# State-space masks: exponents on ScalarE, causal zero in the C-B products, six of sixteen mask products on VectorE

## The edit

ScalarE makes the exponents itself, as relu of (column minus row), four instructions for each head, in pairs of heads ahead of their two exponentials; the exponential then takes the negative of that. Nothing is added above the diagonal any more, where the relu gives zero or more and the exponential at most one; instead `cb` is made twice, once for each direction, as its product with the 0/1 mask of that direction. Of the sixteen mask products of a group, VectorE makes six (heads 5 and 7 of the first direction; 1, 3, 5 and 7 of the second), GpSimd the other ten. VectorE's order of work in a group is written anew around that.

```diff
--- before.py
+++ after.py
@@ -174,7 +174,7 @@
         xdt = alloc(TL, GW)
         E0 = alloc(HPG // 2, T)
         cb_mem = top[0]
-        cb = alloc(TL, P)
+        cb0 = alloc(TL, P)
         NM = 4
         mm = [alloc(TL, P) for _ in range(NM)]
         row_exps = mm[NM - 1].rearrange("p t l -> p (t l)")[0:2 * SH, :]
@@ -200,9 +200,9 @@
         yT = alloc(SI // P, T)
         dtT = yT[0:2 * SH, 4:6, :].rearrange("p a b -> p (a b)")[:, 0:NT]
         rrow = alloc(T)
+        cb = [cb0, rrow.rearrange("p (t l) -> p t l", t=TL)]
         ssum = alloc(T)
         d_col = small[:, 0:SI // P]
-        shut = [tmpd[0].rearrange("p t h -> p (t h)")[:, 0:P].bitcast(BF16)[:, d * P:(d + 1) * P] for d in range(2)]
         assert RAW % 2 == 0
         E = [E0, view(raw_mem, (4, RAW))[:, :, LAT:LAT + T]]
 
@@ -434,6 +434,14 @@
         Z_BEHIND = (2, 1, 1, 0)
 
 
+        BY_VECTOR = ((0, 5), (0, 7), (1, 1), (1, 3), (1, 5), (1, 7))
+
+        def masked(n, by_vector):
+
+            whole, rest = divmod(n, 2 * HPG)
+            mine = [divmod(i, HPG) in BY_VECTOR for i in range(2 * HPG)]
+            return whole * mine.count(by_vector) + mine[:rest].count(by_vector)
+
         one = lambda *banks: tuple((b, b + 1) for b in banks)
         ANY = (0, 8)
         FIRST_BANKS = ([ANY] * 4, [(ANY, ANY)] * 3, (ANY, ANY), ANY)
@@ -847,7 +855,9 @@
 
                     n = (g * 2 + d) * HPG + 2 * b
                     pe.wait_ge(S_("xdt_ready"), (g * 2 + d) * 4 + b + 1)
-                    pe.wait_ge(S_("M_ready"), n + 2)
+                    pe.wait_ge(S_("M_ready"), masked(n + 2, False))
+                    if masked(n + 2, True):
+                        pe.wait_ge(S_("M_masked"), masked(n + 2, True))
                     for c in range(TL):
                         for h in range(2):
                             ins = mmul(yb[h * SHD:(h + 1) * SHD, b * T + c * P:b * T + (c + 1) * P],
@@ -1590,11 +1600,33 @@
                     act.wait_ge(S_("decay_rows_out"), 16)
                     spread(0, 0)
                 spread(g, 1)
+                def exponents(d, h):
+
+                    n = (g * 2 + d) * HPG + h
+                    at = d * SH + g * HPG + h
+                    key = ("R", g, d, h)
+                    act.wait_ge(*is_full(key))
+                    if n >= NM:
+                        before, o = divmod((n - NM) // 2, HPG)
+                        if o == HPG - 1:
+                            act.wait_ge(*is_full(("y", before)))
+                        else:
+                            act.wait_ge(S_("M_used"), before * (HPG - 1) + o + 1)
+                    if n == NM - 1:
+                        act.wait_ge(S_("decay_rows_out"), 16)
+                    for c in range(TL):
+                        ins = run(mm[n % NM][:, c, :], bank(key)[:, c * P:(c + 1) * P], ACT.Relu,
+                                  scale=-1.0, bias=acs[:, TC + c, at:at + 1])
+                    ins.then_inc(is_free(key)[0], 1)
+
                 for d in range(2):
                     for h in range(HPG):
                         n = (g * 2 + d) * HPG + h
+                        if h % 2 == 0:
+                            exponents(d, h)
+                            exponents(d, h + 1)
                         act.wait_ge(*is_free(("R", g, d, h)))
-                        run(mm[n % NM], mm[n % NM], ACT.Exp).then_inc(S_("decay_ready"), 1)
+                        run(mm[n % NM], mm[n % NM], ACT.Exp, scale=-1.0).then_inc(S_("decay_ready"), 1)
                         if d and g < SG - 1 and h == 3:
                             spread(g + 1, 0)
                     if d == 0:
@@ -2090,8 +2122,6 @@
             r4 = res.rearrange("p t (d h) -> p t d h", d=2)
 
             dve.wait_ge(S_("consts_in"), 16 * 3)
-            for d in range(2):
-                v.tensor_scalar(shut[d], mask[d], -1.0, 1e30, ALU.add, ALU.mult)
             step(v.tensor_copy(identb, ident))
             step(v.tensor_copy(selb[0:3 * SH, :], self_[0:3 * SH, :]))
             step(v.tensor_copy(acs3[:, :, :, 0, :], lat))
@@ -2134,8 +2164,12 @@
                 dve.wait_ge(*is_full(key))
                 if g:
 
-                    dve.wait_ge(S_("M_ready"), g * 2 * HPG)
-                v.tensor_copy(cb, bank(key)[:, :].rearrange("p (c l) -> p c l", c=TL)).then_inc(is_free(key)[0], 1)
+                    dve.wait_ge(S_("M_ready"), masked(g * 2 * HPG, False))
+                    dve.wait_ge(S_("M_masked"), masked(g * 2 * HPG, True))
+                for d in range(2):
+                    ins = v.tensor_tensor(cb[d], bank(key)[:, :].rearrange("p (c l) -> p c l", c=TL),
+                                          mask[d].unsqueeze(1).to_broadcast([P, TL, P]), ALU.mult)
+                ins.then_inc(is_free(key)[0], 1)
                 conv(g, "x", 2)
                 z_name = "z%d" % g
                 sum_in(z_name, 0)
@@ -2172,24 +2206,11 @@
                     ins.then_inc(is_free(key)[0], 1)
                     dve.wait_ge(*is_free(key))
 
-                def exponents(d, h):
+                def mask_decay(d, h):
 
                     n = (g * 2 + d) * HPG + h
-                    at = d * SH + g * HPG + h
-                    key = ("R", g, d, h)
-                    dve.wait_ge(*is_full(key))
-                    if n >= NM:
-                        before, o = divmod((n - NM) // 2, HPG)
-                        if o == HPG - 1:
-                            dve.wait_ge(*is_full(("y", before)))
-                        else:
-                            dve.wait_ge(S_("M_used"), before * (HPG - 1) + o + 1)
-                    if n == NM - 1:
-                        dve.wait_ge(S_("decay_rows_out"), 16)
-                    for c in range(TL):
-                        ins = v.scalar_tensor_tensor(mm[n % NM][:, c, :], bank(key)[:, c * P:(c + 1) * P],
-                                                     acs[:, TC + c, at:at + 1], shut[d], ALU.subtract, ALU.add)
-                    ins.then_inc(is_free(key)[0], 1)
+                    dve.wait_ge(S_("decay_ready"), n + 1)
+                    v.tensor_tensor(mm[n % NM], mm[n % NM], cb[d], ALU.mult).then_inc(S_("M_masked"), 1)
 
                 def finish(b):
 
@@ -2207,12 +2228,8 @@
                     dve.wait_ge(S_("z_gated"), 2 * g + 1 + b // 2)
                     v.tensor_tensor(y, y, sz[:, b, :], ALU.mult).then_inc(S_("yz_ready"), 1)
 
-                exponents(0, 0)
-                exponents(0, 1)
                 dve.wait_ge(S_("y_started"), (g + 1) * 4)
                 state_added(0, 1)
-                exponents(0, 2)
-                exponents(0, 3)
                 for i in range(2, 6):
                     if i < 5:
                         state_added(0, i)
@@ -2230,24 +2247,19 @@
                 c22_out(z_name, z_tmp, z_tmp[2])
                 for i in range(2, 5):
                     off_scaled(1, i)
-                    if i > 2:
-                        exponents(0, 2 * i - 1)
                     state_added(1, i)
                     off_added(1, i)
-                    exponents(i // 4, 2 * i % 8)
+                    if i > 2:
+                        mask_decay(0, 2 * i - 1)
                 c21_out(z_name, z_tmp, z_tmp[0])
                 off_scaled(1, 5)
-                exponents(1, 1)
                 off_added(1, 5)
-                exponents(1, 2)
-                exponents(1, 3)
-                for b in range(2):
-                    exponents(1, 2 * b + 4)
-                    exponents(1, 2 * b + 5)
-                    finish(b)
-                    if g == SG - 1:
-                        sum_in("gc0", 1 + b)
-                finish(2)
+                for b in range(HPG // 2):
+                    mask_decay(1, 2 * b + 1)
+                    if b:
+                        finish(b - 1)
+                        if g == SG - 1 and b < 3:
+                            sum_in("gc0", b)
                 finish(3)
                 if g == SG - 1:
                     p15_out("gc0", gc0_tmp)
@@ -2873,8 +2885,10 @@
                 def mask_decay(d, h):
 
                     n = (g * 2 + d) * HPG + h
-                    pool.wait_ge(S_("decay_ready"), n + 1)
-                    g_.tensor_tensor(mm[n % NM], mm[n % NM], cb, ALU.mult).then_inc(S_("M_ready"), 1)
+                    if (d, h) not in BY_VECTOR:
+                        pool.wait_ge(S_("decay_ready"), n + 1)
+                    if (d, h) not in BY_VECTOR:
+                        g_.tensor_tensor(mm[n % NM], mm[n % NM], cb[d], ALU.mult).then_inc(S_("M_ready"), 1)
 
                 for m in range(3):
                     pool.wait_ge(*is_free(("xtok", g, m, 1)))
```

## What the kernel has to compute

```python
causal = jnp.tril(jnp.ones((L, L), dtype=bool))
seg = a_cs[..., :, None] - a_cs[..., None, :]
decay = jnp.exp(jnp.where(causal, seg, -jnp.inf))
cb = jnp.einsum('bclgn,bcsgn->bcgls', cm, bm)
y_diag = jnp.einsum('bcgls,bcgjls,bcsgjp->bclgjp', cb, decay, xdt)
```

## The kernel as it stood

| | |
|---|---|
| measured time, median of 3 (lowest, highest) | 1625.3 us (1622.71, 1626.25) |
| profiled execution, span | 1617.5 us |
| PE busy | 1522.1 us (94%) |
| DVE busy | 897.1 us (55%) |
| ACT busy | 383.7 us (24%) |
| POOL busy | 312.1 us (19%) |
| chain that ended last | PE 79%, DVE 12%, DMA 5%, issue 2%, ACT 1% |

### One profiled run, no edit

How to read it: one execution, slowest core, us unless ns; L and a number is a source line. 1 busy time by engine, 2 the same in 40 slices (tenths; PEclk the granted TensorE clock), 3 DMA queues, 4 the chain that set the end, 5 groups by cost and what they waited for, 6 DMA issues and landing times.

```text
span 1617.5 us, 25586 instructions
## 1 busy us (share of the span) xinstructions
PE 1522.1 (94%) x9970; PEld 1046.3 (65%) x9971; DVE 897.1 (55%) x1520; ACT 383.7 (24%) x692; POOL 312.1 (19%) x315
## 2 busy tenths in 40 slices
PE   5999999999999999999999999999999989999792
PEld 2567567567567788888755558888775665555451
DVE  2557848758758889762277766564262223333224
ACT  4442432432432410001133325101101201111012
POOL 0206516416417500000000000000000032222122
PEclk9999999999999999999999999999999979999996
DMA  9803401401411467221101002132546379999994
GB/s 341 328 22 72 129 15 40 130 24 29 130 40 39 157 238 256 79 100 58 53 1 52 18 35 104 53 123 105 190 175 243 103 251 394 393 396 327 396 340 169
DMA packets 110349, 248.61 MB, mean 154 GB/s; under 512 B 5665, under 2 KB 15142, under 8 KB 110274
## 3 DMA queue, kind: packets, MB, share of 16 engines
q1 hardware_dynamic: 86800, 180.60, 31.0%
q0 software_dynamic: 14288, 48.96, 8.5%
q10 hardware_dynamic: 9186, 18.01, 4.1%
HBM read 225.40 MB, written 22.15 MB: 153 GB/s over the span
## 4 chain that ended last, share of the span: by engine, by line
PE 79%; DVE 12%; DMA 5%; issue 2%; ACT 1%; POOL 0%; ACTq 0%; DVEq 0%; POOLq 0%
PE psum L581 26%; PE psum L1276 9%; PE psum L513 9%; PE psum L1295 4%; PE psum L517 3%; PE psum L527 3%; DMA arena<-exp_w_d 3%; PE psum L694 2%; PE psum L1089 2%; PE psum L971 2%; PE psum L828 1%; DVE arena L2383 1%; PE psum L819 1%; PE psum L853 1%; DVE arena L2161 1%
## 5 line engine op out<-in xcount | busy, mean ns | idle before, releaser
L581 PE MATMUL psum<-arena 128*128 128x256 f32 x2128 | 472.4, 380 | 5.5 <-DVE arena L2051 2.1
L581 PEld LDWEIGHTS psum<-arena 128*128 128x128 f32 x2128 | 400.3, 190 | 73.1 <-issue 18.0
L1276 PE MATMUL psum<-arena 128*32 128x256 f32 x2816 | 169.4, 393 | 16.3 <-DMA arena<-exp_w_d 11.3
L1276 PEld LDWEIGHTS psum<-arena 128*32 128x32 f32 x2816 | 96.8, 112 | 82.0 <-issue 26.1
L513 PE MATMUL psum<-arena 128*128 128x512 f32 x320 | 140.4, 593 | 0.0
L513 PEld LDWEIGHTS psum<-arena 128*128 128x128 f32 x320 | 59.3, 189 | 69.5 <-issue 69.2
L1979 DVE SCALAR_TENSOR_TENSOR arena<-arena 128x772 f32<-128x772 f32 (+1 forms) x96 | 101.9, 1062 | 3.4
L2761 DVE TENSOR_TENSOR arena<-arena,psum 128x128 f32<-128x128 f32 x44 | 12.8, 290 | 154.4 <-ACT arena L1823 154.4
L2877 POOL TENSOR_TENSOR arena<-arena 128x512 f32<-128x512 f32 x64 | 90.8, 1425 | 16.0 <-ACT arena L1597 15.9
L2912 POOL IOTA arena<- 128x4 int32 x1 | 0.1, 131 | 448.3 <-DVEq L476 448.3
L2938 POOL DMA_DIRECT2D slots<-arena x92 | 50.0, 545 | 188.0 <-DVE arena L2771 167.5
(11 more groups left out here) (400 smaller groups left out, 2168.6 us busy)
## 6 DMA issues: line engine op xcount, KB each, us to landing
arena<-exp_w_d SPq DMA_DIRECT2D x48, 2048.0 KB, 19.3
arena<-w_in_d SPq DMA_DIRECT2D x22, 2048.0 KB, 7.9
arena<-ada_w_d POOLq DMA_DIRECT2D x8, 2048.0 KB, 8.9
slots<-arena POOLq DMA_DIRECT2D x1, 9216.0 KB, 27.3
arena<-ada_w_d SPq DMA_DIRECT2D x4, 2048.0 KB, 20.6
arena<-decay_rows ACTq DMA_DIRECT2D x16, 512.0 KB, 6.7
arena<-ssd_proj_d SPq DMA_DIRECT2D x4, 2048.0 KB, 8.0
slots<-arena POOLq DMA_DIRECT2D x92, 64.0 KB, 5.0
```

Source lines behind the costliest of these rows:

```text
L581: ins = mmul(bank((name, at))[:, i * 256:(i + 1) * 256], held[:, k, i * P:(i + 1) * P], passed[:, k, :], start=(p in (1, 5, 6) and i == 0 ...
L1276: ins = mmul(psU[q * R:(q + 1) * R, 0:2 * HF].rearrange("r (w j c) -> r w j c", w=2, c=R), XT[:, k % 2, k // 2, :], by_q[:, :, k, :, q, :] ...
```

## Expected

TensorE was taken to bound the kernel; waits won on state transfers are lost at the second direction's first mask, and only the fourth group can give 2 or 3 us: 1622.5 us, 8 times in 10 between 1615 and 1629.

## Timing with the edit

Run time went up by 0.59%.

The changed kernel took 1634.7 us (median of 4 runs, 1632.09 to 1637.04) against 1625.74 us of the kernel before: ratio 1.0059, 95% interval 1.0039 to 1.0078, about 9 us slower. The prediction was 1622.5 us, between 1615 and 1629.

What follows compares the result with a forecast made beforehand.

Steps and rivals of the forecast that it cites:

- VectorE's relief: Over the kernel, VectorE loses 70.1 us of exponents and takes 24 mask products: some 40 us less work.
- 2 or 3 us at the end of the fourth group: Fourth group, behind the turn's mask, where VectorE is busy 32.0 of 34 us: 2 or 3 us can come off.
- the turn of direction: Second direction's first mask: relus add 2.2 us, 1.01 us goes; plus 1.2 against about 1 us earlier, so arrival as before.
- three quarters idle: ScalarE, three quarters idle where the change acts, gains 256 instructions on PSUM, 71 us.
- the relus' price: On ScalarE, 278 ns per relu; two heads' eight relus take 2.2 us in the series before the second direction's first mask.
- waits on state transfers: State transfers no longer queue behind exponents on VectorE; waits like 0.92 us go, about 2 us a group.
- the waits on masks: The 0.96 us wait for the second direction's first mask grows, losing the waits won ahead of it.

## Looking back

### Why the prediction was wrong

The prediction was that VectorE's relief would be worth 2 or 3 us at the end of the fourth group and otherwise be lost again at the turn of direction: 1622.5 us. The kernel took 1634.7 us, about 9 us more than before.

**Main cause: ScalarE reads the first row spreads of each group too late.** A row spread fills a PSUM bank, and the bank is free for the next spread only when the exponents have read it; before, VectorE read it, now ScalarE's relus do. The prediction took ScalarE for three quarters idle and looked at its order at the turn of direction only. At the head of a group the first relus stand in its program behind the copy of z's first block, which waits for TensorE, and behind two transfers to issue. In the third group the rows were ready at about 377.6 us and the relus began at 380.70; TensorE, which needs the two banks for the next spreads, stood still for 0.82 and 0.64 us. Over the four groups that is 7.3 us of waits that the kernel before does not have; there VectorE had read the rows by then. With these eight relus of each group moved ahead of the copy and the transfers, and nothing else, the kernel took 1624.7 us, 10.0 us less than the changed kernel and level with the one before (ratio 0.9991, 0.998 to 1.0003). The group stretch fell by 9.5 us in the traces (453.97 to 444.47); 7.3 us of it are the waits, and the rest is about the price of one fall of TensorE's clock (1.7 us, below): the trace after has three, this one two. That step was missing from the sum altogether; the relus' price was not the error, since eight of them take 2.16 us against the 2.2 us forecast.

**The turn of direction was drawn rightly, but its second price was not seen.** The series of table load, SiLU, eight relus, load and exponential exists, and from the first `y_part` of a group to the one behind the turn it took 17.59 us (405.77 to 423.36) against 18.14 us before (395.96 to 414.10): the mask arrives about when it did, as forecast. TensorE, with less to wait for ahead of it, stood 1.80 us for it where it had stood 0.96. The relus bring no table load of their own; the load at 419.40 us stands before the exponential. The Trainium skill, "ScalarE: Activation LUTs", section "Table sets: the hidden batching unit", says that cheap functions such as relu are in every table set; the trace agrees, with no load between the SiLU and the relus.

What was overlooked is TensorE's clock. Ahead of the turn's `y_part` in the third group TensorE was busy 0.64 of 2 us, and from about 425 to 428 us the granted clock was 0.50, the 1.2 GHz level: eight projections took 5.29 us instead of 3.60. The trace after has such falls behind two turns and behind the wait at the head of the first group. With the SiLU moved ahead, to where ScalarE is idle, the kernel took 1629.8 us, 4.9 us less, although only 1.1 us of waits went; the mean granted clock over its runs was 0.981 against 0.975. That the clock gives most of those 4.9 us is read from the traces and these means; it was not made to fall or stay by itself. The falls come and go from run to run: a second trace of the kernel before has one in its fourth group, the first has none; with longer waits (all products on GpSimd) a trace has one behind every turn.

**VectorE's relief was worth little.** VectorE did 43.4 us less, and TensorE's waits on state transfers shrank from 6.6 to 1.5 us, 1.3 us a group where about 2 were forecast; the waits on masks grew by 5.9 us (4.6 to 10.5). That these two cancel was forecast, and with the relus ahead of the copy the kernel was no more than level with the one before. The 2 or 3 us at the end of the fourth group were the other term that failed. With the relus moved that group took 124.05 us, against 124.11 us before, in two traces with a fall of the clock there; with the SiLU moved too, 122.15 us against 122.78 us in two without. There too the waits only changed their place: `y_part` waited 3.3 us for masks where it had waited 1.8 us.

With both moves in ScalarE's order the changed kernel took 1619.49 us, faster than before (ratio 0.9964, 0.9947 to 0.998). The two moves add up: 10.0 and 4.9 us apart, 15.2 us together. How much of the 6.7 us under the kernel before belongs to the change is not shown: the SiLU stands at the same place in the kernel before, and moving it there was not tried. The group stretch of the traces accounts for 2.0 to 3.5 us of the 6.7.

**The rival, that mask products on VectorE cost the time, falls for the changed kernel.** VectorE's products end most of the waits before `y_part` (10.5 us), which looks like it. But with all sixteen products back on GpSimd the kernel took 1641.33 us and these waits were 13.1 us; and the two moves in ScalarE's order gave 15.2 us with the products left where they are. At the turn the product itself waits for ScalarE's exponential (1.96 us in the third group). The products are not free even so: with both moves 7.9 us of waits still end with one. VectorE's second C-B product stood in every run of the changed kernel; what it costs alone was not measured. With the exponents back on VectorE beside the six products the kernel took 1636.33 us, not the time of before, because a product then queued behind exponents for the other direction and `y_part` waited up to 3.1 us. So in this order the products gained nothing without the move of the exponents; how the products would do on VectorE in a better order beside the exponents was not tried.

### What to carry to other kernels

An engine's mean load says nothing about the moment at which moved work is due. Before work goes to an idle engine, go through that engine's own program at every place where the work will stand, and look for what stands ahead of it there and itself waits: a copy that waits for TensorE, a transfer to issue, a table load. And a wait named after an engine can belong to the one before it in the chain: move the suspected order by a few lines and look which row of the waits goes.

### What the runs showed of the hardware

VectorE's mask product depends on GpSimd. In the kernel after its shortest, median and longest times are

```profile
L2213 DVE TENSOR_TENSOR arena<-arena x24: 680/1346/1535, 168.9 to 560.7; 128x512 f32<-128x512 f32 x24
```

The same instruction takes 0.68 us where GpSimd is idle and about twice that where a GpSimd product is already under way. The Trainium skill, "GPSIMD Engine Reference", section "1. Specifications", says that GpSimd shares its SBUF interfaces with VectorE and contends with instructions that have two inputs in SBUF; the trace agrees, with 0.69 us at 417.36 us, where GpSimd had nothing to do, and 1.27 us at 421.94 us, where a product of GpSimd had begun 0.54 us earlier.

In these traces the one that begins later pays. With the exponents back on VectorE its product began 0.09 us ahead of GpSimd's in the third group, and so in the other three; VectorE's took its 0.68 us and GpSimd's 2.33 us, where GpSimd's median is 1.27 us in the kernel before:

```profile
415.65 0.68 DVE L2194 TENSOR_TENSOR arena<-arena 128x512 f32<-128x512 f32 x1
...
415.74 2.33 POOL L2906 TENSOR_TENSOR arena<-arena 128x512 f32<-128x512 f32 x1 [4.27 <-ACT arena L1608]
```

Nearly the same pause of TensorE came once without a fall of its clock and once with one: in the first trace of before it was busy 2.29 us of the 4 us ahead of the turn of the third group and the clock stayed at 1.00; after, it was busy 2.20 of 4 us, and behind that the granted clock was 0.50 from 426 to 427 us.
